# Moving statistics, square sums and waits in the last FFN step and at the seams of a two-layer encoder

**Profile.** One profiled execution on the slowest core, in us unless ns is written; L12 is line 12 of the kernel. 1 busy time (PEld: TensorE's weight loads), 2 busy tenths in 40 slices (PEclk: granted clock), 3 DMA queues, 4 the chain that ended last, 5 costly groups with the idle time before them and its releaser, 6 DMA issues.

```text
span 2397.6 us, 32364 instructions
## 1 busy us (share of the span) xinstructions
PE 2347.3 (98%) x11064; PEld 1945.0 (81%) x11064; DVE 1760.6 (73%) x3040; ACT 769.4 (32%) x1492; POOL 836.2 (35%) x631
## 2 busy tenths in 40 slices
PE   8999999999999999999999999999999999999997
PEld 6878887878888888888888788878788888888886
DVE  7988398787667777666758864897766666666677
ACT  4555145532222222222224532454222222222222
POOL 4314000176666666663300010002544444444321
PEclk9999999999999999999999999999999999999998
DMA  8624541344333333331332235223211111111122
GB/s 304 220 80 158 201 151 54 114 178 135 127 126 128 131 130 117 121 114 51 125 141 106 77 124 206 103 88 132 88 53 52 52 52 52 52 52 43 44 83 84
DMA packets 55104, 266.91 MB, mean 111 GB/s; under 512 B 6496, under 2 KB 6624, under 8 KB 36960
## 3 DMA queue, kind: packets, MB, share of 16 engines
q1 hardware_dynamic: 54288, 264.83, 32.2%
q10 hardware_dynamic: 720, 0.86, 0.1%
HBM read 196.45 MB, written 69.21 MB: 111 GB/s over the span
## 4 chain that ended last, share of the span: by engine, by line
PE 79%; DVE 10%; issue 3%; ACT 2%; POOL 0%; DVEq 0%; ACTq 0%; POOLq 0%
PE bank L480 25%; PE bank L482 25%; PE bank L481 25%; DVE x L1831 2%; PE bank L991 2%; PE bank L829 1%; DVE u_lo L1817 1%; DVE silu L1806 1%; PE bank L837 1%; DVE qpe L1652 0%; DVE aT_lo L1777 0%; ACT w L1449 0%; PE bank L486 0%; PE bank L487 0%; DVE x L1895 0%
## 5 line engine op out<-in xcount | busy, mean ns | idle before, releaser
L480 PE MATMUL bank<-h_hi,w 128*128 128x512 f32 x1792 | 702.1, 392 | 0.0
L482 PE MATMUL bank<-h_hi,w 128*128 128x512 f32 x1792 | 698.2, 390 | 0.0
L481 PE MATMUL bank<-h_lo,w 128*128 128x512 f32 x1792 | 697.8, 389 | 0.0
L1831 DVE TENSOR_TENSOR x<-x,bank 128x512 f32<-128x512 f32 x768 | 469.9, 680 | 3.1 <-PE bank L482 0.5
L690 POOL TENSOR_TENSOR w<-raw,w 128x512 fp32r<-128x512 f32 x230 | 333.3, 1474 | 259.2 <-ACT w L1449 109.7
L482 PEld LDWEIGHTS bank<-h_hi,w 128*128 128x128 f32 x1792 | 336.7, 188 | 70.5
L481 PEld LDWEIGHTS bank<-h_lo,w 128*128 128x128 f32 x1792 | 336.9, 188 | 68.8
L480 PEld LDWEIGHTS bank<-h_hi,w 128*128 128x128 f32 x1792 | 336.9, 188 | 68.7
L742 POOL TENSOR_TENSOR wd<-down_raw,wd 128x512 fp32r<-128x512 f32 x120 | 162.9, 1365 | 480.9 <-ACT wd L1442 480.9
L480 PE MATMUL bank<-u_hi,wd 128*128 128x512 f32 x560 | 220.3, 393 | 4.5 <-issue 2.1
L481 PE MATMUL bank<-u_lo,wd 128*128 128x512 f32 x560 | 218.1, 390 | 0.0
(11 more groups left out here) (213 smaller groups left out, 3964.5 us busy)
## 6 DMA issues: line engine op xcount, KB each, us to landing
w<-parked SPq DMA_DIRECT2D x81, 1024.0 KB, 4.8
raw<-in_wffn SPq DMA_DIRECT2D x88, 512.0 KB, 3.6
parked<-w SPq DMA_DIRECT2D x27, 1024.0 KB, 6.6
parked<-p SPq DMA_DIRECT2D x27, 1024.0 KB, 4.8
down_raw<-in_wffn SPq DMA_DIRECT2D x44, 512.0 KB, 3.7
raw<-in_watt SPq DMA_DIRECT2D x27, 512.0 KB, 4.5
praw<-in_watt SPq DMA_DIRECT2D x27, 512.0 KB, 5.7
x_kept<-x SPq DMA_DIRECT2D x4, 2048.0 KB, 9.6
```

Of the source, the lines that this page charges most:

```text
L480: nc.tensor.matmul(out_ap, lhs[0], rhs[0], start=first, stop=False)
L481: nc.tensor.matmul(out_ap, lhs[0], rhs[1], start=False, stop=False)
L482: return nc.tensor.matmul(out_ap, lhs[1], rhs[0], start=False, stop=last)
L1831: nc.vector.tensor_tensor(xn, xn, bank[banks + m][:], op).then_inc(s_acc.sem, 1)
```

**Starting point.**

- time, median of 3 (lowest to highest): 2398.69 us (2398.58 to 2399.43)
- time of the profiled execution: 2399.43 us
- its span: 2397.6 us
- TensorE busy: 2347.3 us, 98%
- VectorE, ScalarE, GpSimd busy: 73%, 32%, 35%
- chain of waits, TensorE's share: 79%
- chain of waits, VectorE's share: 10%

**Reference program.**

```python
def _rms(x, g):
    y = x * lax.rsqrt(jnp.mean(x * x, axis=-1, keepdims=True) + EPS)
    return y * g

def _layer(x, ...):
    z = _rms(x, attn_norm[l]) @ w_in[l]
    ...                                     # two kinds of attention on the columns of z
    x = x + jnp.concatenate([y_diff, y_mla], axis=-1) @ w_o[l]
    h = _rms(x, ffn_norm[l])
    x = x + (jax.nn.silu(h @ w_gate[l]) * (h @ w_up[l])) @ w_down[l]
    return x

def _trunk(x, ...):
    for l in range(DEPTH):                  # DEPTH = 2, D_MODEL = 1024, D_FF = 2816
        x = _layer(x, ...)
    return _rms(x, final_norm)
```

**Patch.** It has six parts. The spread `RB y2` comes one place earlier in TensorE's list, ahead of `P vm2`. GpSimd's low part `W 23` comes ahead of the square additions `AD 5` to `AD 7`. The first gate product of each FFN waits for `ob7`'s addition to x where it waited for `ob6`'s. In the last chunk of each layer `gated_lo` of the first unit comes ahead of `previous`. The squares of the first request's final norm are added by GpSimd where VectorE added them, and the sums and the spread that use them come later in the last gate and up products (after 6 and 5 of 8 tiles, where it was 4 and 1). In the program's end VectorE's outputs and additions are in another order, and GpSimd takes five squares of the second request where it took four.

```diff
 TENSOR_ORDER
-    ... | S 16 | P vm0 | S 17 | P vm1 | P vm2 | RB y2 | S 18 | P vm3 | ...
+    ... | S 16 | P vm0 | S 17 | P vm1 | RB y2 | P vm2 | S 18 | P vm3 | ...
 GPSIMD_ORDER
-    ... | W 22 | AD 3 | AD 4 | AD 5 | AD 6 | AD 7 | W 23 | W 24 | W 25 | W 26
+    ... | W 22 | AD 3 | AD 4 | W 23 | AD 5 | AD 6 | AD 7 | W 24 | W 25 | W 26
-POOL_SQUARES = 4
+POOL_SQUARES = 5
-SUMS_BEFORE, SPREAD_BEFORE = 4, 1
+SUMS_BEFORE, SPREAD_BEFORE = 6, 5
 GpSimd, end of a layer
-                if l < L - 1:
-                    add_squares("next", l)
+                add_squares("next", l)
 TensorE, gate_up, first chunk
-                        pe.wait_ge(s_xo.sem, s_xo.half_at(l, 1, OUTS["ob7" if ev else "ob6"]))
+                        pe.wait_ge(s_xo.sem, s_xo.half_at(l, 1, len(OUTS) - 1))
 VectorE, last chunk
                     gated(SEVEN, ev, silu[ev % 2], ...)
+                    gated_lo(ev, unit)
                     if ev == 0:
                         previous(SEVEN)
-                    gated_lo(ev, unit)
-                    if ev == 0:
                         dve.wait_ge(s_acc.sem, s_acc.step_at(l, SEVEN - 1, NACC - 1))
                         sums_undone(0)
...
                 for ev in range(KT):
                     down_add(ev)
-                    if final and ev:
-                        square_add("next", l, ev - 1)
-                if final:
-                    square_add("next", l, KT - 1)
 VectorE, end of the program
-            dve.wait_ge(s_pe, 2)
-            output(0, 0)
             dve.wait_ge(s_silu.sem, s_silu.step_at(l, SEVEN, 3))
             nc.vector.tensor_tensor(silu[1][:], silu[1][:], row, ALU.mult).then_inc(s_up.sem, 1)
-            for m in range(1, 5):
+            dve.wait_ge(s_pe, 2)
+            for m in range(3):
                 output(0, m)
...
             nc.vector.tensor_tensor(silu[1][:], zu[:], silu[1][:], ALU.mult).then_inc(s_gated.sem, 1)
+            output(0, 3)
+            gated_lo(3, LAST_UNITS[3])
+            output(0, 4)
             output(0, 5)
-            gated_lo(3, LAST_UNITS[3])
+            for k in range(4):
+                down_add(KT + k)
             output(0, 6)
             output(0, 7)
-            for k in range(POOL_SQUARES + 2):
+            for k in range(4, KT):
                 down_add(KT + k)
-            final_add(4)
-            down_add(KT + 6)
-            final_add(5)
-            down_add(KT + 7)
-            final_add(6)
-            final_add(7)
+                if k > POOL_SQUARES:
+                    final_add(k - 1)
+            final_add(KT - 1)
```

More of the change, by code:

```diff
@@ L71 @@
 TENSOR_ORDER = order("""
[L72 to L81, removed]
+    V | P q0 | P k0 | P q1 | S 0 | Pa k1 | S 1 | Pb k1 | T 0 | S 2 | Pa q2 | S 3 | T 1 | Pb q2 | Pa k2 | S 4 | T 2 |
+    A 0 | S 5 | Pb k2 | T 3 | Pa q3 | A 1 | S 6 | T 4 | Pb q3 | ST y0 | S 7 | T 5 | P k3 | S 8 | T 6 | Pa kpe | A 2 |
+    S 9 | Pb kpe | T 7 | RB y0 | Pa ckv | S 10 | A 3 | T 8 | S 11 | Pb ckv | T 9 | ST y1 | S 12 | T 10 | Pa cq0 |
+    RB y1 | S 13 | Pa cq1 | ST ckv | T 11 | Pb cq0 | S 14 | RB ckv | Pb cq1 | S 15 | ST cq | A 4 | T 12 | RB cq |
+    T 13 | A 5 | T 14 | P kn0 | P pe0 | P qn0 | T 15 | ST y2 | A 6 | A 7 | S 16 | P vm0 | S 17 | P vm1 | RB y2 |
+    P vm2 | S 18 | P vm3 | T 16 | P kn1 | ST y3 | P qn1 | S 19 | P kn2 | RB y3 | S 20 | P pe1 | S 21 | T 17 | S 22 |
+    P qn2 | T 18 | A 8 | S 23 | P kn3 | P oa0 | T 19 | P qn3 | T 20 | A 9 | S 24 | S 25 | S 26 | S 27 | T 21 | P oa1 |
+    S 28 | T 22 | P oa2 | T 23 | A 10 | S 29 | T 24 | S 30 | A 11 | T 25 | P oa3 | T 26 | P oa4 | T 27 | S 31 | A 12 |
+    T 28 | A 13 | ST n | T 29 | P oa5 | T 30 | P oa6 | T 31 | A 14 | A 15 | P oa7 | P ob0 | P ob1 | P ob2 | RB n |
+    P ob3 | P ob4 | P ob5 | P ob6 | P ob7
 """)
@@ L110 @@
 GPSIMD_ORDER = order("""
-    W 0 | W 1 | W 2 | W 3 | W 4 | W 5 | W 6 | W 7 | W 8 | W 9 | W 10 | W 11 | W 12 | W 13 | W 14 | W 15 | W 16 | W 17
-    | W 18 | W 19 | AD 0 | AD 1 | AD 2 | W 20 | W 21 | W 22 | AD 3 | AD 4 | AD 5 | AD 6 | AD 7 | W 23 | W 24 | W 25 |
-    W 26
+    W 0 | W 1 | W 2 | W 3 | W 4 | W 5 | W 6 | W 7 | W 8 | W 9 | W 10 | W 11 | W 12 | W 13 | W 14 | W 15 | W 16 |
+    W 17 | W 18 | W 19 | AD 0 | AD 1 | AD 2 | W 20 | W 21 | W 22 | AD 3 | AD 4 | W 23 | AD 5 | AD 6 | AD 7 | W 24 |
+    W 25 | W 26
 """)
```

**Forecast.** TensorE, 98% busy, was taken as the bound, so only new or filled TensorE waits count; 4 + 2.1 + 1.3 + 1.5 - 1.4 = +7.5 us, stated as +7, gave 2405.7 us, range 2401 to 2410.

**Effect.** Run time went up by 0.64%.

The changed kernel takes 2415.06 us (median; 2414.55 to 2415.96) against 2399.06 us before: the ratio is 1.0064, with a 95% interval of 1.0048 to 1.0081. It is slower by 15 to 16 us, and the predicted range ended at 2410. The profiled execution took 2414.82 us.

What follows compares the result with a forecast made beforehand.

Steps and rivals of the forecast that it cites:

- the price of a lower clock: Behind layer 1's gate wait: matmuls of 0.41 us instead of 0.28 after a 2.79 us wait, so 1 us added.
- the wait for the column sums: W 23 ahead of AD 5: 2.7 us of GpSimd work in a gap with 1.3 us usable, sums 1.3 us later.
- the early low part: Last chunk of each layer: twelve additions wait for ScalarE's high part and the subtraction, +1.3 us per layer, 2.1 after give-back.
- The gate wait: First gate product waits for ob7's addition: 3.1 us new wait plus 1 us clock in layer 1, +4; layer 0, 0.
- The squares on GpSimd: First request's final norm: eight squares at 1.4 us each end near 2363.9 against 2360.5; about +1.3 us after hiding.
- The fifth square on GpSimd: At the program's end, GpSimd's fifth square adds 0.2 us.
- The earlier spread: RB y2 fits into the 1.55 us wait, about 0.36 us less in each of four halves: -1.4 us.

**Why the prediction was wrong.**

The forecast was 2405.7 us, between 2401 and 2410, slower; the kernel took 2415.06. The direction and the places were right, the size was not.

**Main cause.** The change makes TensorE, 98% busy, wait at six places for work that now comes later on VectorE or GpSimd, and its clock falls to the lower level behind several of those waits. The changed kernel is 0.64% slower (0.48 to 0.81%); with those waits filled by unused matmuls it is 0.32% slower (0.20 to 0.43%), and the granted clock behind them stays at 1.00. So about half of the loss, some 7 us, is lower clock. The rest is the waits, some 10 us, less the 1.8 us that an earlier spread gained. About 1 us of the 7 was gained at a seam where the kernel before has a low stretch of its own.

**The step that failed: the price of a lower clock.** The prediction saw in the kernel before that a wait of 2.79 us was followed by matmuls of 0.41 us instead of 0.28, and put down 1 us for this at one place, the gate wait of layer 1. For the other waits it put the lower clock at nothing, and gave no reason. In the changed kernel's profiled execution the clock did not fall at that gate wait but at four other waits, and filling these with unused matmuls gained 3.1, 1.1, 1.7 and 1.5 us there: 7.4 us where 1 us was forecast. With W 23 moved alone, the wait for the column sums grew from 0.5 to 1.9 us, the 1.4 us that were forecast as 1.3, but the shift of TensorE grew by 2.9 us, because matmuls behind it started every 0.43 us instead of every 0.23. In the whole change that place cost 4.4 us. So the wait was right, and the place cost over twice its forecast alone and over three times in the whole change.

**The second mis-sized term: the early low part.** The prediction took 1.3 us per layer, less half a microsecond: 2.1 in all. Moved alone it cost 4.8 us (0.11 to 0.30%). The step that was missing: ScalarE writes the high part into an operand that TensorE is still reading, so it has to wait for four products first, and the low part, with the additions now behind it, waits too. The trace of layer 0 shows the chain: ScalarE idle 3.1 us until TensorE's matmul, as before the change, VectorE idle 1.3 us until ScalarE, TensorE idle 2.2 us until VectorE's first addition, where it had waited 0.2. Before the change VectorE spent that time on additions. The two waits grew by 4.3 us together; in the profiled execution of this run the clock fell behind both, and the two places cost 7.4 us.

**The gate wait: its length right, its total in part by luck.** Forecast were 4 us in layer 1 and none in layer 0. Alone, the wait for ob7's addition cost 4.6 us (0.09 to 0.28%); in the whole change the two places cost 3.0 and 1.7 us. The new wait was 2.9 to 3.1 us at each, as read from the two start times. The lower clock, forecast in layer 1 alone, fell in both layers with this wait alone and only in layer 0 in the whole change, so that the total near 4 us is in part luck. In layer 0 most was given back, as forecast: a later wait of 3.6 us for the norm's root went away, though the next wait grew by 1.1 us. On the way to that root seven of VectorE's thirteen 128x4 operations had taken 0.96 to 1.20 us beside GpSimd's work, and the others 0.16 or 0.17 us. In the changed kernel only two were slow (0.93 and 1.22 us), because the delayed ones came when GpSimd had finished. The Trainium skill's page SBUF — State Buffer, section "SBUF: two separate sides", says that the port pair that VectorE and GpSimd share is an exclusive lock: whichever operation that needs it starts first holds it for its whole instruction, and the other blocks. The two groups of durations agree with it; no run here shows the lock itself.

**The squares on GpSimd: the wait right, the clock missed.** Moved to GpSimd, the eight squares took 1.4 us each and so came later than on VectorE; TensorE waited 2.0 us where it had waited 0.7, as forecast (+1.3). The clock fell behind it, and the place cost 2.9 us in the whole change. The fifth square on GpSimd was forecast at 0.2 us; with the new order of the program's end, the wait for the last column sums grew by 0.5 us (2.89 to 3.41). The profiled execution hides this: the sums behind that wait ran at the lower clock before (1.86 us) and not after (1.05 us), so TensorE came through the end 0.3 us sooner.

**The earlier spread: right, and a little better.** It filled part of a wait of 1.55 us in each of four seams; forecast were -1.4 us, and the four shifts make -1.8.

**Additivity.** The gate wait, the low part and W 23 alone and the rest together add up to 13.2 us by the timed runs against 15.4 us for the whole, within the intervals; an interaction of a microsecond or two is neither shown nor excluded.

**What to carry to other kernels.**

On the engine that bounds the kernel, price a new wait twice: its length, and the stretch at the lower clock that can follow it, which cost here some 7 us in all beside some 10 us of waits. Before moving an instruction ahead of others on its engine, follow its operands' buffers back to who still reads them: an early place in the order is worth nothing when the input can't be written yet, and all that stood behind it now waits too. A tie of one semaphore to a later event is read off in advance as the difference of two start times in the trace.

**What was not expected of the hardware.**

The length of a wait alone did not decide whether the clock fell. At the same place in layer 1, a wait of 3.14 us in the changed kernel was followed by matmuls at full speed (0.40 us each), and one of 2.97 us, in the kernel with the gate wait alone, by matmuls of 0.63 us. At the left products of layer 1, a wait of 2.48 us was followed by matmuls of 0.39 us in the changed kernel, and by matmuls of 0.63 us in the kernel with the early low part alone. A wait of only 1.88 us was followed by the lower clock in layer 0. What decides is not shown. The Trainium skill's page TensorE: Matmul & The Clock Gate, section "Part 1: The HAM clock gate", says that the gate watches TensorE's activity without regard to when the program starts, so that the number of slow matmuls varies from run to run; these pairs of waits fit that, though no run here tests it. That matmuls on no useful data made the program faster by 7 us is the plainest sign of what the lower clock costs.
